# Due times by stage in a delta-rule kernel, deeper buffers in its last attention pass, and shared weight loads

## What was changed

Four edits. (1) Each instruction gets a bias that is added to its due time: -10 for stage B, 0 for A2, +25 for A1. `merge` sets it, and the two streams are now emitted in turns. (2) The four projection weights of the delta rule are loaded for two neighbouring heads as one piece of 256 columns, shared by both streams; the first four are emitted ahead of `phase1`. (3) In the last attention pass the staging buffers rotate over 9 instead of 2 and the cosine buffers over 8 instead of 2, in space that the streams leave, and its rotary add runs on VectorE. (4) The output phase's gate and projection weights are loaded in pieces of 512 columns instead of 256.

```diff
...
@@ -54,12 +54,14 @@
         self.heirs = []
         self.lanes = {}
         self.lane = None
+        self.bias = 0.0
 
     def emit(self, eng, fn, reads=(), writes=(), excl=(), dma=False, cost=0.5):
         ins = Ins(eng, fn, dma)
         ins.cost = cost
         ins.seg = self.seg
         ins.prio = 0.0
+        ins.bias = self.bias
         self.lane[2].append(ins)
         deps = {}
         for k in reads:
@@ -148,7 +150,7 @@
         LAT = 0.3
         for t0, t1, li in self.lanes.values():
             for n_, i in enumerate(li):
-                i.prio = -(t0 + (t1 - t0) * n_ / len(li))
+                i.prio = -(t0 + (t1 - t0) * n_ / len(li) + i.bias)
         segs = {}
         for ins in self.order:
             segs.setdefault(ins.seg, []).append(ins)
@@ -673,13 +675,21 @@
     MSET(P, mhalf[:, 4:8], 0.5, writes=["mhalf"])
     TS(P, "dve", dnwh, dnwh, 0.5, None, ALU.mult, reads=["dnw0"], writes=["dnwh"])
     TS(P, "dve", two_i, k.ident_b[:], 2.0, None, ALU.mult, reads=["ident_b"], writes=["two_i"])
-    phase1(k, mhalf, ngc, egc, edl, qbeta, egl)
     names = ["dq", "dk", "dv", "dz"]
     C4 = 4 * C
 
+    wq2 = [A.alloc(128, (8, 256), BF16) for _ in range(4)]
+
+    def wheads(h):
+        for ti in (1, 0, 2, 3):
+            wload(k, wq2[ti], k.w_in, OFF[names[ti]] + h * 128, 256, 8, "wq%d" % ti)
+
+    wheads(0)
+    phase1(k, mhalf, ngc, egc, edl, qbeta, egl)
+
     def stream(sid, heads):
+        wq = [w_[:, :, sid * 128:(sid + 1) * 128] for w_ in wq2]
         K_ = lambda name: "s%d_%s" % (sid, name)
-        wq = [A.alloc(128, (8, 128), BF16) for _ in range(4)]
         dg = A.alloc(128, (12, 128), BF16)
         raw = [A.alloc(128, (515,), BF16) for _ in range(3)]
         th = [A.alloc(128, (512,), F32) for _ in range(2)]
@@ -724,8 +734,8 @@
             t0 = b * 512
             hk = hkeys(t0, 512)
             if b == 0:
-                for ti in range(4):
-                    wload(k, wq[ti], k.w_in, OFF[names[ti]] + h * 128, 128, 8, K_("wq%d" % ti))
+                if sid == 0 and h > 0:
+                    wheads(h)
                 for ti in range(3):
                     for j in range(4):
                         col = ti * 32 + h * 4 + j
@@ -737,7 +747,7 @@
             for ti in (1, 0, 2):
                 for kc in range(8):
                     MM(P, pA1[:, :], wq[ti][:, kc, :], hT[:, kc, t0:t0 + 512], start=(kc == 0), stop=(kc == 7),
-                       reads=[K_("wq%d" % ti)] + hk, excl=kA1)
+                       reads=["wq%d" % ti] + hk, excl=kA1)
                 CPY(P, "act", raw[ti][:, 3:515], pA1[:, :], writes=[K_("raw%d" % ti)], excl=kA1)
                 yield
                 for j in range(4):
...
@@ -899,28 +909,35 @@
             act_ = list(gs)
             while act_:
                 for gg in list(act_):
+                    P.bias = gg[1]
                     try:
-                        next(gg)
-                        yield
+                        next(gg[0])
                     except StopIteration:
                         act_.remove(gg)
+                        continue
+                    finally:
+                        P.bias = 0.0
+                    yield
 
         units = [(h, b) for h in heads for b in range(8)]
         NU = len(units)
         yield from stageA1(units[0][0], units[0][1], 0)
-        yield from merge(stageA1(units[1][0], units[1][1], 1), stageA2(units[0][0], units[0][1], 0))
+        yield from merge((stageA1(units[1][0], units[1][1], 1), 0.0), (stageA2(units[0][0], units[0][1], 0), 0.0))
         for ui in range(NU):
-            xs_ = [stageB(units[ui][0], units[ui][1], ui)]
+            xs_ = [(stageB(units[ui][0], units[ui][1], ui), -10.0)]
             if ui + 1 < NU:
-                xs_.append(stageA2(units[ui + 1][0], units[ui + 1][1], ui + 1))
+                xs_.append((stageA2(units[ui + 1][0], units[ui + 1][1], ui + 1), 0.0))
             if ui + 2 < NU:
-                xs_.append(stageA1(units[ui + 2][0], units[ui + 2][1], ui + 2))
+                xs_.append((stageA1(units[ui + 2][0], units[ui + 2][1], ui + 2), 25.0))
             yield from merge(*xs_)
 
-    for sid in range(2):
-        P.use_lane("stream%d" % sid, 22.0 + 12.0 * sid, MIX_END)
-        for _ in stream(sid, [sid, sid + 2, sid + 4, sid + 6]):
-            pass
+    gens = [stream(sid, [sid, sid + 2, sid + 4, sid + 6]) for sid in range(2)]
+    left = 2
+    while left:
+        left = 0
+        for sid, g_ in enumerate(gens):
+            P.use_lane("stream%d" % sid, 22.0 + 12.0 * sid, MIX_END)
+            left += next(g_, 0) is None
 
 def phase2b(k):
     P, A = k.P, k.A
@@ -949,6 +966,23 @@
     sc = 128.0 ** -0.25
     names = ["ak", "aq", "av"]
     NT = 32
+    SG, CS = list(stg), list(cs)
+
+    def deepen():
+        AX = A.part(k.off_r + 12288, 2560)
+        more = P.keys("wq", "s0_", "s1_", "ngc", "egc", "edl", "qbeta", "egl", "cw", "dnw", "mhalf", "two_i")
+        nk_ = []
+        for i in range(7):
+            SG.append(AX.alloc(128, (2, 130), F32))
+            nk_ += ["t_stg%d%s" % (i + 2, e_) for e_ in ("", "m", "o", "d0", "d1")]
+        for i in range(8):
+            CS.append(AX.alloc(128, (64,), F32))
+            nk_.append("t_cs%d" % (i + 2))
+        P.seed(nk_, more)
+
+    def stage(J):
+        i = J % 2 if J < 5 * NT else J % 9
+        return SG[i], "t_stg%d" % i
 
     def wloads(ps_):
         gi, hp = 2 - ps_ // 2, ps_ % 2
@@ -968,8 +1002,9 @@
 
     def proj(J):
         gi, hp, d, n, base = where(J)
-        c_ = cs[J % 2]
-        ck = "tn_cs%d" % (J % 2)
+        ci = J % 2 if J < 5 * NT else 2 + J % 8
+        c_ = CS[ci]
+        ck = "tn_cs%d" % ci if ci < 2 else "t_cs%d" % ci
         sl = J % 3
         b0, b1 = banks(J)[0:2]
         DMA(P, "sp", c_, bass.AP(k.c_cs.tensor, base * 64, [[d * 64, 128], [1, 64]]), writes=[ck])
@@ -994,7 +1029,7 @@
         TT(P, "dve", t1, pv[:, :, 0:32], cc, ALU.mult, reads=[ck], writes=["tn_t1"], excl=pk_)
         TT(P, "dve", t2v, sw, ss, ALU.mult, reads=[ck], writes=["tn_t2"], excl=pk_)
         ACTV(P, tm[:, :, 32:128], pv[:, :, 32:128], AF.Copy, reads=[tk], writes=[tk + "r"], excl=pk_, scale=sc)
-        TT(P, "pool", tm[:, :, 0:32], t1, t2, ALU.add, reads=["tn_t1", "tn_t2", tk], writes=[tk + "s"])
+        TT(P, "pool" if J < 5 * NT else "dve", tm[:, :, 0:32], t1, t2, ALU.add, reads=["tn_t1", "tn_t2", tk], writes=[tk + "s"])
         if J >= 5 * NT:
             pt = psf[5][:, :].bitcast(BF16)
             for x in range(4):
...
@@ -1068,6 +1103,7 @@
         if J % NT == 0:
             wloads(J // NT)
         if J == 5 * NT:
+            deepen()
             phase3w(k)
         proj(J)
         if J > 0:
...
@@ -1093,9 +1129,11 @@
     wpb = k.wpb = AW.alloc(128, (4, D), BF16)
     ws = (("ga", wga, k.w_in, 8), ("gb", wgb, k.w_in, 8), ("pa", wpa, k.w_proj_a, 8), ("pb", wpb, k.w_proj_b, 4))
     P.seed(["w%s%d" % (w_[0], q) for w_ in ws for q in range(4)], old)
-    for q in range(4):
+    for q in range(2):
         for nm, wt_, src, nk in ws:
-            wload(k, wt_[:, :, q * 256:(q + 1) * 256], src, (OFF[nm] if nm in OFF else 0) + q * 256, 256, nk, "w%s%d" % (nm, q))
+            c0 = (OFF[nm] if nm in OFF else 0) + q * 512
+            DMA(P, "pool", wt_[:, :, q * 512:(q + 1) * 512], src[0:nk * 128, c0:c0 + 512].rearrange("(kc p) c -> p kc c", p=128),
+                writes=["w%s%d" % (nm, 2 * q), "w%s%d" % (nm, 2 * q + 1)])
     A1 = A.part(k.off_r + 6144, 6144)
     k.wo = A1.alloc(128, (8, D), BF16)
     obt = k.obt = [A1.alloc(128, (4, 512), BF16) for _ in range(2)]
```

More of the change, by code:

```diff
@@ L25 @@
     __slots__ = ("eng", "fn", "deps", "odeps", "dma", "need", "sem", "val", "cost", "seg", "idx",
-                 "prio", "nrem", "succ", "fin", "waits")
+                 "prio", "bias", "nrem", "succ", "fin", "waits")
     def __init__(self, eng, fn, dma):
@@ L755, in stageA1 @@
                     MM(P, pA1[:, c * 128:(c + 1) * 128], hT[:, kc, t0 + c * 128:t0 + (c + 1) * 128], wq[3][:, kc, :],
-                       start=(kc == 0), stop=(kc == 7), reads=[K_("wq3")] + hk, excl=kA1)
+                       start=(kc == 0), stop=(kc == 7), reads=["wq3"] + hk, excl=kA1)
             zi = ui % 3
@@ L1012, in attn @@
         sb = J % 2
-        st, sk = stg[J % 2], "t_stg%d" % (J % 2)
+        st, sk = stage(J)
         kk = ["t_qkT%d" % sl] + (["t_qkT%d" % sp_] if n > 0 else [])
@@ L1087, in phase3w @@
     psf = k.psf
-    old = P.keys("s0_", "s1_", "ngc", "egc", "edl", "qbeta", "egl", "cw", "dnw", "mhalf", "two_i")
+    old = P.keys("wq", "s0_", "s1_", "ngc", "egc", "edl", "qbeta", "egl", "cw", "dnw", "mhalf", "two_i")
     AW = A.part(k.off_w, 14336)
```

## The program it belongs to

```python
h = rms_norm(x)
dq, dk, dv, dz, db, da, aq, ak, av, ga, gb = split(h @ w_in)
# mixer A: gated delta rule, 8 heads x 128
qkv = silu(causal_depthwise_conv([dq, dk, dv], width 4)); q, k = l2_normalize(q), l2_normalize(k)
beta, g = sigmoid(db), -exp(a_log) * softplus(da + dt_bias)
# per chunk: a = strict_lower(kb @ k.T * decay); t_inv = inverse(a + 1); u = t_inv @ vb; w = t_inv @ (kb * exp(gc))
def step(state, xs):                      # sequential over the chunks
    v_new = u - w @ state
    o = q_dec @ state + qk @ v_new
    state = state * g_last + k_dec.T @ v_new
y_a = (rms_norm(o) * silu(dz)) @ w_proj_a
# mixer B: rotary attention, 3 groups x 4 heads, (window, dilation) = (128,1), (512,4), (2048,16)
# query t attends t - j*dilation, j = 0..128; groups merged by their softmax denominators
y_b = merge_groups(softmax_attention(rope(aq), rope(ak), av)) @ w_proj_b
x = x + (sigmoid(ga) * y_a + sigmoid(gb) * y_b) @ w_out
gate, up = split(rms_norm(x) @ w_gate_up)             # 2 x 2816
out = rms_norm(x + (silu(gate) * up) @ w_down)
```

## Baseline

| | before |
|---|---|
| median of 3 runs | 3322.48 us |
| profiled execution | 3319.85 us, span of its slowest core 3318.3 us |
| spans of the 8 cores | 3285.1 to 3318.3 us |
| TensorE matmul busy | 3123.9 us (94%) |
| VectorE, ScalarE, GpSimd busy | 1778.1, 1580.1, 916.0 us |
| chain that ended last | TensorE 82%, DMA 7%, VectorE 6%, ScalarE 2%, GpSimd 1% |
| HBM | 276.23 MB read, 67.70 MB written, 104 GB/s |

### One profiled run, no edit

How to read it: one execution, slowest core, us unless ns; L and a number is a source line. 1 busy time by engine, 2 the same in 40 slices (tenths; PEclk the granted TensorE clock), 3 DMA queues, 4 the chain that set the end, 5 groups by cost and what they waited for, 6 DMA issues and landing times.

```text
span 3318.3 us, 62314 instructions; the slowest of 8 cores (3285.1 to 3318.3 us)
## 1 busy us (share of the span) xinstructions
PE 3123.9 (94%) x24278; PEld 1989.7 (60%) x24678; DVE 1778.1 (54%) x4012; ACT 1580.1 (48%) x4149; POOL 916.0 (28%) x1253
## 2 busy tenths in 40 slices
PE   5899999999999999999868999999899999999999
PEld 3587777777777777777656544444344444444444
DVE  4777767768677686676735565665221222222222
ACT  4767767666777767667634434333211211111111
POOL 4444544445444444443320112111111000000000
PEclk9999999999999999999978999999999999999999
DMA  7533553256225353523386343343576245345422
GB/s 165 121 76 68 82 91 67 65 78 95 69 67 88 65 90 73 80 63 71 62 146 124 101 141 125 112 147 105 104 115 105 89 77 102 89 64 114 89 39 89
DMA packets 406744, 307.93 MB, mean 93 GB/s; under 512 B 237744, under 2 KB 369456, under 8 KB 406448
## 3 DMA queue, kind: packets, MB, share of 16 engines
q1 hardware_dynamic: 284400, 224.54, 25.9%
q0 software_dynamic: 122048, 79.37, 18.1%
HBM read 276.23 MB, written 67.70 MB: 104 GB/s over the span
## 4 chain that ended last, share of the span: by engine, by line
PE 82%; DMA 7%; DVE 6%; ACT 2%; POOL 1%; issue 1%; SPq 0%; DVEq 0%; POOLq 0%
PE psf L401 79%; DVE arena L429 3%; PE psf L404 2%; DMA ob_d<-arena 2%; DVE arena L438 2%; DMA arena<-w_in 1%; ACT arena L412 1%; POOL arena L429 1%; ACT arena L407 1%; DMA arena<-w_gate_up 1%; DMA arena<-arena 0%; DVE arena L433 0%; DMA arena<-w_down 0%; DMA arena<-gcT_d 0%; DMA arena<-c_cs 0%
## 5 line engine op out<-in xcount | busy, mean ns | idle before, releaser
L401 PE MATMUL psf<-arena 128*128 128x128 bf16 (+3 forms) x21715 | 3034.1, 296 | 118.3 <-ACT arena L412 18.4
L401 PEld LDWEIGHTS psf<-arena 128*128 128x128 bf16 x22050 | 1849.6, 103 | 1193.1 <-ACT arena L412 34.2
L429 POOL TENSOR_TENSOR arena<-arena 128x4 f32<-128x4 f32 (+4 forms) x704 | 642.1, 924 | 962.9 <-DVE arena L429 418.1
L429 DVE TENSOR_TENSOR arena<-psf,arena 128x128 f32<-128x128 f32 (+3 forms) x944 | 471.6, 523 | 745.6 <-PE psf L401 726.1
L407 ACT ACTIVATE arena<-psf 128x512 f32<-128x512 f32 (+2 forms) x770 | 428.6, 566 | 768.6 <-PE psf L401 731.0
L412 ACT CAST arena<-psf 128x512 bf16<-128x512 f32 (+1 forms) x896 | 470.7, 544 | 269.1 <-PE psf L401 261.2
L438 DVE SCALAR_TENSOR_TENSOR arena<-arena,psf 128x512 bf16<-128x512 f32 (+2 forms) x640 | 342.0, 546 | 209.3 <-PE psf L401 166.1
L407 ACT ACTIVATE arena<-arena 128x128 bf16<-128x128 f32 (+6 forms) x592 | 271.9, 477 | 356.0 <-DVE arena L429 311.4
L429 DVE TENSOR_TENSOR arena<-arena,psf 128x512 bf16<-128x512 bf16 (+1 forms) x640 | 328.5, 523 | 180.5 <-PE psf L401 157.0
L412 ACT COPY arena<-psf 128x256 f32<-128x256 f32 (+2 forms) x467 | 224.3, 485 | 211.7 <-PE psf L404 144.7
L404 PE MATMUL psf<-ident_b,arena 128*128 128x128 bf16 x1918 | 196.1, 226 | 68.5 <-DVE arena L438 27.2
(11 more groups left out here) (34 smaller groups left out, 555.6 us busy)
## 6 DMA issues: line engine op xcount, KB each, us to landing
arena<-w_gate_up POOLq DMA_DIRECT2D x40, 1024.0 KB, 11.5
arena<-x SPq DMA_DIRECT2D x64, 512.0 KB, 4.1
ob_d<-arena SPq DMA_DIRECT2D x192, 130.0 KB, 2.1
arena<-ob_d SPq DMA_DIRECT2D x32, 780.0 KB, 4.4
arena<-gcT_d SPq DMA_DIRECT2D x64, 256.0 KB, 3.6
x_d<-arena SPq DMA_DIRECT2D x32, 512.0 KB, 2.8
arena<-x_d SPq DMA_DIRECT2D x32, 512.0 KB, 3.5
out<-arena SPq DMA_DIRECT2D x32, 512.0 KB, 2.6
```

What stands on the lines that cost most here:

```text
L401: P.emit("pe", lambda e: e.matmul(out, lhsT=lhsT, rhs=rhs, start=start, stop=stop), reads=reads, excl=excl, cost=c)
L429: P.emit(eng, lambda e: e.tensor_tensor(out=out, in0=in0, in1=in1, op=op), reads=reads, writes=writes, excl=excl, cost=c)
```

## A guess before measuring

TensorE was taken to set the time, so only its idle time and low clock could be won: 3322 - 45 (last pass) - 7 (start), with 0 for the delta rule, gives 3270 us, 8 times in 10 within 3240 to 3302 us.

## On the chip

New time over old: 0.9885, so faster.

The changed kernel takes 3288.64 us (median of 3 runs, 3279.96 to 3290.41) against 3322.48 us. That is 34 us or 1.0% faster by the medians; the ratio is 0.9885, with a 95% interval from 0.9845 to 0.9924, or 1.15%. The same changed kernel on another chip took 3293.64 us (median of 3 runs, 3280.43 to 3296.40). Some executions fall into a slower state of the chip, whatever the kernel, and all times, ratios and spans here leave them out, other than the median before, of three runs of which one was such (3650.81 us).

The account below looks back on a forecast made before the run.

Parts of the forecast that it names:

- TensorE is the bound, and only its idle time and low clock can be won: Whole kernel: TensorE, 3124 us busy of a 3318 us span, sets the time; only idle time and low clock are winnable.
- The last pass, 45 us of at most 55: Last attention pass: nine staging and eight cosine buffers outlast 12 us transfers; 45 us won after leaving 10 for weight traffic.
- the allowance for traffic, 10 us: Last attention pass: 10 of the at most 55 us left unwon because the weight traffic stays, in larger pieces.
- The start, 7 us: Kernel start, TensorE idle from 30 to 40 us: weights loaded first come in time, x later; 7 us won of 10.
- The delta-rule stage, 0: Delta-rule stage, TensorE idle 20 us of 400: reordering by due times and waits on shared weights taken as equal, 0 won.
- the feared case: Delta-rule stage, slower side: three head changes each stall by 15 us, 45 us lost.
- The way to the other side, 3361 us: Whole kernel, strongest slower case: 45 us of head-change stalls, 14 us of reordering, only 20 us won in the last pass.

## Review

### Why the prediction held, and which of its terms did not

**The main cause.** The kernel became 34 us faster (3322.48 to 3288.64 us), for two reasons. The due times by stage let the delta-rule streams end earlier: with the biases set to 0 they ended at 1688.7 us, with them at 1666.8 us, and the kernel's span, as the median of the cores over all runs, was 21 to 24 us longer without them. And the last attention pass fell from 172.4 to 147.2 us, about half of it by its deeper buffers together with the rotary add on VectorE: with these alone undone it took 160.3 us, and the span was 12 to 15 us longer. The other 12 us of the pass are not shown to belong to one edit. Two other parts of the change gave back some of the gain: the pieces of 512 columns cost the last pass 8 to 9 us beside deep buffers (137.9 us with the old pieces of 256 columns), and the weights shared by two streams cost some 9 us (streams end at 1656.8 us with own weights). What each edit is worth was measured by undoing it alone, so these figures do not add up to the whole.

**TensorE is the bound, and only its idle time and low clock can be won: right.** Its busy time hardly moved, 3123.9 to 3128.0 us, and the span fell.

**The last pass, 45 us of at most 55: right in kind, the largest miss in size.** It gave 25 us. Two things went wrong. The ceiling was taken from a rate: 718 matmuls from 1655 to 1783 us at the pace of the 60 us behind them, 0.1015 us each. But that stretch begins before the streams end (1685.6 us on that core), so it holds the handover. In the 45 us from 1655 to 1700 us TensorE issued 309 matmuls before and 312 in the changed kernel, on cores whose streams end at 1685.6 and 1683.5 us; at 0.1015 us each, 309 take 31 us, so some 14 of the 55 us lay there, and none of them was won. With seven eighths of the weight traffic left out the pass still took 132.4 us; against 172.4 us that makes 40 us the ceiling with the handover as it is in the changed kernel. And the allowance for traffic, 10 us, was 13 to 15: 146 or 147 against 132.4 us.

A third thing was given nothing in the forecast. The new buffers lie in the space of the streams and wait for their last users, so the first cosine load of the pass moved from 39 us ahead of the streams' end to 2 us behind it, and its first store from 7 to 17 us behind it. From 20 us ahead of the end to 20 us behind it TensorE issues some 280 weight loads before, 299 in the changed kernel with two buffers, and 245 and 258 in its two executions (medians of the cores, added up over three windows). What that costs the kernel was not run by itself.

How traffic still reaches TensorE, when no staging buffer is short any more, can be read in the chain of the changed kernel's core 3 (start, us, what):

```profile
1683.45 1.90 PE psf L403 x8
...
1694.54 2.53 PE psf L403 x24
1697.66 4.04 SPq L448
1701.79 15.04 DMA ob_d<-arena
1716.89 10.19 DMA arena<-ob_d
1728.55 2.56 PE psf L403 x11
```

and in its waits (total, times, longest, us) from 1660 to 1840 us:

```profile
PE psf L406 <- DVE arena L431: 17.4, 3, 13.8
...
DVE arena L431 <- DMA arena<-ob_d: 15.5, 1, 15.5
```

The read for the first join may only start when the pass's first stores have landed (15.04 us), then takes 10.19 us itself; VectorE, whose order is fixed at build time, stands before the join's first operation for 15.5 us, and TensorE's transposes stand behind VectorE for 13.8 us. The wait moved from buffer reuse to a true dependence that deeper buffers cannot hide. Moving the joins 12 iterations later in the program was meant to test this, but the scheduler put the first join's read in the same place and its wait stayed (14.8 us on one core). The kernel's span still fell by 13 us, with the later joins' reads 15 us and more later, while the last pass of the one profiled execution was only 5 us shorter. So the first join's share of the 13 us is argued from this chain and not shown by a run. What is shown is that the 13 us go with the traffic.

The rows say what the traffic does to a small transfer: on this core the stores of 130 KB land in 2.5 us as the median of the whole run and in 15.0 us from 1660 to 1740 us. The Trainium skill, "DMA: Bandwidth & Descriptors", section on queues, rings and completion order, says that each engine takes turns between the queues that have work, a packet at a time; the trace agrees in that these stores pass ahead of weights queued before them (w_out took 88.3 us to land), yet at six times their usual time. With seven eighths of the weights left out they land in 1.9 to 2.4 us on every core, from 1660 to 1760 us.

**The start, 7 us: wrong.** The step was that weights loaded first would come in time. But the weights of one stream had been among the first loads before: both kernels issue five loads of w_in from 2.7 us on. What moved to the front is the other stream's half, issued from 17 us on before. Core 2 before, then core 2 of the changed kernel:

```profile
2.74 4.40 POOL L446 DMA_DIRECT2D arena<-w_in  x5
...
17.10 1.79 POOL L446 DMA_DIRECT2D arena<-w_in  x2
```

```profile
2.75 4.39 POOL L448 DMA_DIRECT2D arena<-w_in  x5
```

The pieces at the front are thus twice as large (the profile lists 512 KB, where it had 256 KB; the prediction said 512 KB of the old ones), and they took longer. The chain of before held one load of 23.74 us from 18.01 us on; after, on the slowest core:

```profile
6.23 31.73 DMA arena<-w_in
```

It ends at 37.96 us instead of 41.75: both run beside the loads of x on DMA engines that are full (share 1.12 to 1.16 from 20 to 30 us). On core 2, the one read before, TensorE's longest wait for a weight was 12.5 us before and 11.8 us after. The first output of the streams left at 176.8, then 174.2 us; with the old loads and the rest of the change it left at 172.6 us. The term was 0 within what these runs can tell.

**The delta-rule stage, 0: the zero was a balance of two equal terms, and they were not equal.** The streams ended 11 us earlier. The due times were worth 22 us and were given nothing of their own; the shared weight buffer was expected to stall the head changes, and it costs some 9 us in all, less than the 45 us of the feared case. By the streams' end, 1688.7 us is with shared weights alone, 1656.8 with due times alone, 1666.8 with both. The fourth corner, 1678.2 us with neither, is the kernel before, which also has two buffers and so does some of the last pass's work ahead of this mark; with two buffers the changed kernel's streams ended at 1673.9 us. So the three corners with deep buffers give the sizes, and some of the 11 us may be work that only moved behind the mark.

**The sum.** Forecast 45 + 7 + 0 = 52 us, measured 34: 20 us too much in the last pass and 7 at the start, 11 too little in the streams, which by the two stages makes 36 us; the medians of the cores' spans differ by 37 us and the slowest cores by 34. The forecast of 3270 us came within 19 us in part by luck, since the 11 us of the streams, given as 0, stood against the misses elsewhere. The way to the other side, 3361 us, needed three stalls of 15 us and only 20 us won in the last pass; the second half nearly came true, the first did not.

### What to carry to other kernels

A rate taken from a good stretch and laid over a bad one counts every loss there as winnable; take out first what the change does not touch (here the handover between two stages) and what the same traffic will still hold. When buffers are made deeper under heavy DMA traffic, look for the first true dependence through memory behind them, a store that is read back, because the wait moves there. When the new buffers lie in the space of the stage before, look at what they now wait for: two old buffers had let the pass begin before that stage was done. And undo the edits one by one even when the whole is faster: here two of four parts were costs, the shared weights and, beside deep buffers, the larger transfers.

### What the runs showed of the hardware that was not expected

Larger DMA pieces were not kinder to the small transfers beside them. With 512 columns a piece all weights were queued within 8 us and the last pass took 147.2 us; with 256 columns, whose queueing paused for 3.56 and 8.89 us, it took 137.9 us, although the DMA packets of the whole run fell from 390104 to 382808 with the larger ones. The stores of 130 KB from 1660 to 1760 us landed in 9.3 to 12.2 us with the larger pieces and in 7.8 to 10.1 us with the smaller ones (medians of each of the 8 cores). Whether the pause or the packet size does it was not tried.

TensorE started the last pass at its lower clock. Two groups of eight matmuls of 256 columns, on core 3 of the changed kernel:

```profile
1683.45 1.89 PE L403 MATMUL psf<-arena 128*128 128x256 bf16 x8 [0.58 <-DVE arena L435]
...
1690.23 1.05 PE L403 MATMUL psf<-arena 128*128 128x256 bf16 x8 [0.47 <-ACT arena L414]
```

That is 0.24 and 0.13 us each, nearly the factor of two between 1.2 and 2.4 GHz: the granted clock is 0.50 from 1680 to 1685 us and 1.00 from 1690 to 1695 us. The window between 1670 and 1690 us has a granted clock of 0.66 and TensorE busy 11.50 of 20 us. The Trainium skill, "TensorE: Matmul & The Clock Gate", part 1, says that the clock is given by how busy the engine has been lately; the trace agrees, and a handover between stages is therefore paid for twice, once idle and once slow. It happened once more in this pass: from 1710 to 1730 us, while VectorE waited for the first join's read, TensorE was busy 6.23 of 20 us and the granted clock was 0.67.
